# In every split-weight product, TensorE's terms with the high half come first and its wait for the low half moves to the last term

**Profiler page.** The page is one execution under the profiler, slowest core; times in us unless marked ns, Lnnn a source line. Parts: engine busy times, 40 slices in busy tenths (PEclk is TensorE's granted clock), DMA queues, the critical chain, the costliest instruction groups (busy, mean ns, idle before and its releaser), DMA issues.

```text
span 826.0 us, 9955 instructions
## 1 busy us (share of the span) xinstructions
PE 749.9 (91%) x3403; PEld 604.0 (73%) x3403; DVE 552.5 (67%) x600; ACT 418.8 (51%) x447; POOL 339.8 (41%) x215
## 2 busy tenths in 40 slices
PE   4999999999999999999459999999999999988994
PEld 3877977788877878887147777777777777766783
DVE  5859474553355513954648999899999999864635
ACT  6383633442333423113317777777677667754623
POOL 3250500002110017112116777677777777786211
PEclk9999989999889999999859999999999999988998
DMA  8731322223122265321927999999999999967102
GB/s 249 227 103 51 127 70 98 89 77 102 52 77 76 77 203 206 102 102 28 412 95 246 364 375 362 371 372 369 371 369 382 369 377 371 384 252 267 65 1 102
DMA packets 55880, 173.30 MB, mean 210 GB/s; under 512 B 6792, under 2 KB 25768, under 8 KB 43432
## 3 DMA queue, kind: packets, MB, share of 16 engines
q1 hardware_dynamic: 46040, 146.13, 47.3%
q10 hardware_dynamic: 6352, 14.16, 4.8%
q0 software_dynamic: 3456, 12.58, 4.3%
HBM read 156.08 MB, written 16.78 MB: 209 GB/s over the span
## 4 chain that ended last, share of the span: by engine, by line
PE 61%; DVE 15%; issue 11%; ACT 7%; DMA 3%; POOL 2%; SPq 0%; DVEq 0%; ACTq 0%; POOLq 0%
PE bank L1593 18%; PE bank L1595 17%; PE bank L1594 17%; ACT whi L878 4%; DVE wlo L1176 4%; PE bank L1793 2%; PE bank L1694 1%; DVE heT_lo L1496 1%; DVE xc L1251 1%; DMA raw<-in_w_in_dram 1%; PE bank L1692 1%; DVE he L1491 1%; PE bank L1705 1%; PE bank L1691 1%; PE bank L1759 1%
## 5 line engine op out<-in xcount | busy, mean ns | idle before, releaser
L737 POOL TENSOR_TENSOR wlo<-raw,whi 128x512 fp32r<-128x512 f32 x127 | 257.0, 2031 | 387.4 <-ACT whi L878 387.0
L1176 DVE TENSOR_TENSOR wlo<-raw,whi 128x1536 fp32r<-128x1536 f32 x127 | 295.7, 2337 | 90.6 <-ACT whi L878 83.2
L878 ACT ACTIVATE whi<-raw 128x2048 fp32r<-128x2048 f32 x127 | 243.7, 1920 | 115.5 <-PE bank L1595 109.8
L1593 PE MATMUL bank<-whi,XT_hi 128*128 128x512 f32 x256 | 104.6, 408 | 8.8 <-POOL wlo L737 6.5
L1593 PE MATMUL bank<-hT_hi,whi 128*128 128x512 f32 x256 | 106.4, 416 | 4.2 <-POOL wlo L737 4.2
L1594 PE MATMUL bank<-hT_lo,whi 128*128 128x512 f32 x256 | 104.4, 408 | 0.0
L1595 PE MATMUL bank<-hT_hi,wlo 128*128 128x512 f32 x256 | 104.1, 407 | 0.0
L1595 PE MATMUL bank<-whi,XT_lo 128*128 128x512 f32 x256 | 100.8, 394 | 0.0
L1594 PE MATMUL bank<-wlo,XT_hi 128*128 128x512 f32 x256 | 100.4, 392 | 0.0
L1593 PEld LDWEIGHTS bank<-whi,XT_hi 128*128 128x128 f32 x256 | 48.5, 189 | 26.3 <-issue 15.8
L1593 PEld LDWEIGHTS bank<-hT_hi,whi 128*128 128x128 f32 x256 | 51.2, 200 | 16.3 <-issue 5.0
(11 more groups left out here) (257 smaller groups left out, 1256.1 us busy)
## 6 DMA issues: line engine op xcount, KB each, us to landing
raw<-in_w_exp_gate_dram SPq DMA_DIRECT2D x32, 1024.0 KB, 7.2
raw<-in_w_exp_up_dram SPq DMA_DIRECT2D x32, 1024.0 KB, 7.3
raw<-in_w_exp_down_dram SPq DMA_DIRECT2D x32, 1024.0 KB, 6.9
raw<-in_w_in_dram SPq DMA_DIRECT2D x18, 1024.0 KB, 5.5
expert_out_scratch<-Y SPq DMA_DIRECT2D x16, 512.0 KB, 3.0
gates_scratch<-stage ACTq DMA_DIRECT2D x16, 256.0 KB, 2.4
raw<-in_w_out_dram SPq DMA_DIRECT2D x4, 1024.0 KB, 5.3
raw<-in_w_ple_gate_dram SPq DMA_DIRECT2D x4, 1024.0 KB, 11.3
```

The lines of the kernel that those rows point to most:

```text
L737: pool.tensor_tensor(wlo[c % SPLIT_SLOTS][:, DVE_COLS:], raw[raw_slot[c]][:, DVE_COLS:], whi[c % SPLIT_SLOTS][:, DVE_COLS:].bitcast(F32), ...
L878: act.activation(whi[c % SPLIT_SLOTS][:], raw[raw_slot[c]][:], copy).then_inc(hi_ready, 1)
L1176: dve.tensor_tensor(wlo[c % SPLIT_SLOTS][:, 0:DVE_COLS], raw[raw_slot[c]][:, 0:DVE_COLS], whi[c % SPLIT_SLOTS][:, 0:DVE_COLS].bitcast(F32) ...
L1593: pe.matmul(dst, lhs[0], rhs[0], start=first, stop=False)
```

**Old kernel.**

- median of three runs: 829.04 us (825.51, 829.04, 1075.03)
- span of the profiled execution: 826.0 us
- PE busy: 749.9 us (91%), 3403 matmuls
- VectorE busy: 552.5 us (67%)
- ScalarE busy: 418.8 us (51%)
- GpSimd busy: 339.8 us (41%)
- 470 to 740 us (experts): PE, VectorE, ScalarE, GpSimd busy: 252.7, 245.5, 191.7, 193.4 us of 270
- 470 to 740 us: share of the DMA engines, rate: 0.93, 364 GB/s
- 100 to 340 us: PE busy: 234.5 us of 240

**Computes.**

```python
def trunk(x, p, ...):
    h = rms_norm(x, norm_mix)
    q, k, v, xr, xg, gate_attn, gate_rnn = split(h @ w_in)              # w_in 1024 x 4608
    y_attn = stick_breaking_attention(q, k, v) @ w_attn_o               # 512 x 1024
    y_rnn = rg_lru_branch(xr, xg, ...) @ w_rnn_o                        # 512 x 1024
    x = x + (sigmoid(gate_attn) * y_attn + sigmoid(gate_rnn) * y_rnn) @ w_out
    h = rms_norm(x, norm_moe)
    for e in range(16):                                                 # top 2 of 16 for each token
        he = silu(h @ w_gate[e]) * (h @ w_up[e])                        # 1024 x 512 each
        y = y + combine[:, e:e + 1] * (he @ w_down[e])                  # 512 x 1024
    x = x + y
    x = x + sigmoid(rms_norm(x, norm_ple) @ w_ple_gate) * (p @ w_ple_proj)
    return rms_norm(x, norm_final)
```

**Change tried.** TensorE no longer waits for both halves of a chunk ahead of a product. It waits for the high half, issues for all slices the two matmuls that use it (high x high and the other operand's low part x high), then waits for the low half and issues the third matmul of all slices. Every weight product is changed in this way: the input projections, the two branch outputs, `w_out`, the experts and the two products of the embedding. The matmuls are the same in number and shape. The order of the other engines' programs is unchanged, and so is the end of a chunk's use. The diff, with its new helpers, the first kind of product and those of the experts:

```diff
@@ -1594,14 +1594,22 @@
                 pe.matmul(dst, lhs[0], rhs[1], start=False, stop=False)
                 return pe.matmul(dst, lhs[1], rhs[0], start=False, stop=last)
 
-            def chunk(c, k, it=0):
-
-                s = c % SPLIT_SLOTS
-                n = c + 1 + PER_IT * it
-                pe.wait_ge(hi_ready, n)
-                pe.wait_ge(lo_dve, n)
-                pe.wait_ge(lo_pool, n)
-                return [t[s][:].rearrange("p (k n) -> p k n", k=k) for t in (whi, wlo)]
+            def high(c, k, it=0):
+
+                pe.wait_ge(hi_ready, c + 1 + PER_IT * it)
+                return whi[c % SPLIT_SLOTS][:].rearrange("p (k n) -> p k n", k=k)
+
+            def low(c, k, it=0):
+
+                pe.wait_ge(lo_dve, c + 1 + PER_IT * it)
+                pe.wait_ge(lo_pool, c + 1 + PER_IT * it)
+                return wlo[c % SPLIT_SLOTS][:].rearrange("p (k n) -> p k n", k=k)
+
+            def two(dst, lhs, rhs, first):
+
+                pe.matmul(dst, lhs[0], rhs[0], start=first, stop=False)
+                a, b = (lhs[1], rhs[0]) if len(lhs) == 2 else (lhs[0], rhs[1])
+                return pe.matmul(dst, a, b, start=False, stop=False)
 
             def used(ins):
                 ins.then_inc(w_used, 1)
...
@@ -1627,13 +1635,16 @@
                         c, j = chunk_of[kind, job[1]], job[2]
                     else:
                         c, j = chunk_of[kind, job[1] // 2], job[1] % 2
-                    w = chunk(c, KD)
+                    w = high(c, KD)
                     b = wait_free(pe, job)
                     for k in range(KD):
                         if job == JOBS[0]:
                             wait_read(pe, ("hT", k))
-                        ins = mm3(b[:], [t[:, k, P * j:P * j + P] for t in w], [t[:, k, :] for t in hT],
-                                  k == 0, k == KD - 1)
+                        two(b[:], [w[:, k, P * j:P * j + P]], [t[:, k, :] for t in hT], k == 0)
+                    w = low(c, KD)
+                    for k in range(KD):
+                        ins = pe.matmul(b[:], w[:, k, P * j:P * j + P], hT_hi[:, k, :], start=False,
+                                        stop=(k == KD - 1))
                     ins.then_inc(full_of(job), 1)
                     if job == JOBS[0]:
...
@@ -1799,11 +1828,14 @@
                 for half in range(2):
                     if half == 1 and between:
                         between()
-                    w = chunk(c + half, 4, it)
+                    w = high(c + half, 4, it)
                     for k in range(4):
                         kk = 4 * half + k
-                        ins = mm3(b[:], [t[par][:, kk, :] for t in (XT_hi, XT_lo)], [t[:, k, :] for t in w],
-                                  kk == 0, kk == KD - 1)
+                        two(b[:], [t[par][:, kk, :] for t in (XT_hi, XT_lo)], [w[:, k, :]], kk == 0)
+                    w = low(c + half, 4, it)
+                    for k in range(4):
+                        kk = 4 * half + k
+                        ins = pe.matmul(b[:], XT_hi[par][:, kk, :], w[:, k, :], start=False, stop=(kk == KD - 1))
                     ins.then_inc(w_used, 1)
 
             def XT_done(key, it):
@@ -1836,12 +1868,18 @@
                 wait_read(pe, ("heT", par), it=it)
                 ys = [wait_free(pe, ("Y", par, n), it=it) for n in range(2)]
                 for half in range(2):
-                    w = chunk(c + 2 + half, 2, it)
+                    w = high(c + 2 + half, 2, it)
                     for k in range(2):
                         kk = 2 * half + k
                         for n in range(2):
-                            ins = mm3(ys[n][:], [t[:, kk, :] for t in (heT_hi, heT_lo)],
-                                      [t[:, k, HALF * n:HALF * n + HALF] for t in w], kk == 0, kk == KF - 1)
+                            two(ys[n][:], [t[:, kk, :] for t in (heT_hi, heT_lo)],
+                                [w[:, k, HALF * n:HALF * n + HALF]], kk == 0)
+                    w = low(c + 2 + half, 2, it)
+                    for k in range(2):
+                        kk = 2 * half + k
+                        for n in range(2):
+                            ins = pe.matmul(ys[n][:], heT_hi[:, kk, :], w[:, k, HALF * n:HALF * n + HALF],
+                                            start=False, stop=(kk == KF - 1))
                             if kk == KF - 1:
                                 ins.then_inc(full_of(("Y", par, n)), 1)
                     if half == 0:
...
```

More of the change, by code:

```diff
@@ L1645, in _ @@
                     _, g, j = job
-                    w = chunk(chunk_of["v", g], KD)
+                    c = chunk_of["v", g]
                     b = wait_free(pe, job)
@@ L1649, in _ @@
                         i = 2 * j + a
+                        w = high(c, KD)
                         for k in range(KD):
-                            ins = mm3(b[:, 256 * a:256 * a + 256], [t[:, k, P * i:P * i + P] for t in hT],
-                                      [t[:, k, :] for t in w], k == 0, k == KD - 1)
+                            two(b[:, 256 * a:256 * a + 256], [t[:, k, P * i:P * i + P] for t in hT],
+                                [w[:, k, :]], k == 0)
+                        w = low(c, KD)
+                        for k in range(KD):
+                            ins = pe.matmul(b[:, 256 * a:256 * a + 256], hT_hi[:, k, P * i:P * i + P], w[:, k, :],
+                                            start=False, stop=(k == KD - 1))
                     ins.then_inc(full_of(job), 1)
@@ L1655, in _ @@
                     m = job[1]
-                    w = chunk(chunk_of["ro", m // 4], 4)
+                    c = chunk_of["ro", m // 4]
+                    w = high(c, 4)
                     b = wait_free(pe, job)
@@ L1660, in _ @@
                     for k in range(4):
-                        ins = mm3(b[:], [t[:, k, P * (m % 4):P * (m % 4) + P] for t in w],
-                                  [t[:, k, :] for t in (r_hi, r_lo)], k == 0, k == 3)
+                        two(b[:], [w[:, k, P * (m % 4):P * (m % 4) + P]], [t[:, k, :] for t in (r_hi, r_lo)], k == 0)
+                    w = low(c, 4)
+                    for k in range(4):
+                        ins = pe.matmul(b[:], w[:, k, P * (m % 4):P * (m % 4) + P], r_hi[:, k, :], start=False,
+                                        stop=(k == 3))
                     ins.then_inc(full_of(job), 1)
@@ L1722, in _ @@
             for m in range(KD):
-                w = chunk(chunk_of["ao", m // 4], 4)
+                c = chunk_of["ao", m // 4]
+                w = high(c, 4)
                 b = wait_free(pe, ("ya", m))
                 for k in range(4):
-                    ins = mm3(b[:], [t[:, k, P * (m % 4):P * (m % 4) + P] for t in w],
-                              [t[:, k, :] for t in (o_hi, o_lo)], k == 0, k == 3)
+                    two(b[:], [w[:, k, P * (m % 4):P * (m % 4) + P]], [t[:, k, :] for t in (o_hi, o_lo)], k == 0)
+                w = low(c, 4)
+                for k in range(4):
+                    ins = pe.matmul(b[:], w[:, k, P * (m % 4):P * (m % 4) + P], o_hi[:, k, :], start=False,
+                                    stop=(k == 3))
                 ins.then_inc(full_of(("ya", m)), 1)
@@ L1731, in _ @@
                 for kh in range(2):
-                    w = chunk(chunk_of["wo", n, kh], 4)
+                    c = chunk_of["wo", n, kh]
                     for i in range(T):
                         key = ("x2", n, i)
+                        w = high(c, 4)
                         b = wait_free(pe, key) if kh == 0 else bank[banks.at[key][0]]
@@ L1738, in _ @@
                                 pe.wait_ge(merged_ready, 4 * kh + k + 1)
-                            ins = mm3(b[:], [t[:, 4 * kh + k, P * i:P * i + P] for t in (m_hi, m_lo)],
-                                      [t[:, k, :] for t in w], kh == 0 and k == 0, kh == 1 and k == 3)
+                            two(b[:], [t[:, 4 * kh + k, P * i:P * i + P] for t in (m_hi, m_lo)], [w[:, k, :]],
+                                kh == 0 and k == 0)
+                        w = low(c, 4)
+                        for k in range(4):
+                            ins = pe.matmul(b[:], m_hi[:, 4 * kh + k, P * i:P * i + P], w[:, k, :], start=False,
+                                            stop=(kh == 1 and k == 3))
                         if kh == 1:
@@ L1912, in _ @@
                 wait_read(pe, ("pT", k))
-            w = chunk(C_TAIL, KP)
             for i in range(T):
                 for n in range(2):
+                    w = high(C_TAIL, KP)
                     b = wait_free(pe, ("pp", i, n))
                     for k in range(KP):
-                        ins = mm3(b[:], [t[:, k, P * i:P * i + P] for t in (pT_hi, pT_lo)],
-                                  [t[:, k, HALF * n:HALF * n + HALF] for t in w], k == 0, k == KP - 1)
+                        two(b[:], [t[:, k, P * i:P * i + P] for t in (pT_hi, pT_lo)],
```

(16 more changed lines are left out.)

**Predicted.** TensorE was taken as the busiest engine, but not alone in setting the pace where the change acts. 829.0 - 1 (experts) - 1 (first product) = 827 us; with earlier times of 825.5 to 829.0, the forecast was 826.5 us, range 820 to 832.

**Effect.** New time over old: 1.0085, so slower.

The changed kernel takes 834.7 us (median of five runs, 833.7 to 835.9) against 827.9 us of the kernel before (median of five runs, two of them newer than the 829.0 us above): ratio 1.0085, 95% interval 1.006 to 1.011. One run of the kernel before took 1075 us; it counts as slow, and all ratios here are of fast runs. The profiled execution took 833.7 us with a span of 831.7 us.

What follows compares the result with a forecast made beforehand.

Steps and rivals of the forecast that it cites:

- the removed waits would come back as a wait for `heT_lo`: Experts: nearly all of the 6.5 us of waits for low halves returns as another wait, for heT_lo before the down product.
- 1 us of the 6.5 us of waits in the experts: Experts: of 22 waits for low halves, about 0.3 us each and 6.5 us together, 1 us was granted as gain.
- 0.5 us a step forecast: Experts: TensorE reaches the down product about 0.5 us earlier and waits for heT_lo 0.5 us longer.
- a gain of 1 us outside the experts: Very first product: it starts near 16.7 us instead of 17.50 but must wait for hT_lo too, gaining 1 us.
- the forecast of 23.6 us: Very first product: its end, after eight low terms of 0.23 us, at 23.6 us against about 24.6 before.
- The rival named in the prediction: Some 190 products: a second wait point breaks the matmul flow, 0.08 us each, adding 15 us: 842 us; no separate chance given.

**Why the prediction was right about the wait and wrong about the time.**

**The main cause.** The change makes TensorE arrive sooner at the down product of each expert step, where it must wait for `heT_lo`, the low half of the transposed hidden tile. VectorE makes that tile only behind a low half of 4.5 us, so it comes no sooner. TensorE's idle time in front of it grows from 10.7 to 25.6 us over 15 steps, 0.7 to 1.7 us each, and in four of the steps the granted clock falls to half (1.2 of 2.4 GHz) while the down product runs. Such a step takes 21.65 us where its neighbours take 20.0. The down product lies on the chain, so the 1.65 us count in full: 6.6 us of the 8.9 us that the experts lose. Two runs show it from both sides. With six useless matmuls in the idle gap of each step but the last the changed kernel went from 834.7 to 829.2 us, and no step was left above 19.85 us before the last two. With `heT_lo` moved ahead of the low half on VectorE it took 811.3 us. The other 2.3 us are smaller growths of the other steps, told below.

**Right: the removed waits would come back as a wait for `heT_lo`.** The prediction read from the chain that TensorE's waits for low halves lie in a stretch that the chain bypasses over ScalarE and VectorE. After the change the 6.5 us of waits for GpSimd in the experts are zero, and no step is shorter than before except the last, 16.3 against 16.7 us.

**Wrong: 1 us of the 6.5 us of waits in the experts was granted as a gain, with nothing on the other side.** This is the step that failed. The prediction took a longer idle time for free because the end of the wait does not move. It is not free for TensorE's clock, and the experts lost 8.9 us. The trace of before had a hint, in one product of the recurrent branch's output, where a wait of 2.03 us is followed by matmuls 0.43 us apart:

```profile
303.80 0.51 PE L1593 MATMUL bank<-r_hi,whi 128*128 128x512 f32 x1 [2.03 <-ACT yr L981]
304.11 0.63 PE L1594 MATMUL bank<-r_lo,whi 128*128 128x512 f32 x1
304.54 0.63 PE L1595 MATMUL bank<-r_hi,wlo 128*128 128x512 f32 x1
```

In the experts, their last step apart, a wait of 0.6 to 0.8 us a step left the clock whole; one of 1.8 us did not always. The growth was also underrated, 0.5 us a step forecast and 1.0 us measured. The forecast took the listed idle time of the waits for low halves. By start times one step of before spent 0.26 and 0.47 us on two of them, and the matmul behind each started 0.31 us later and not 0.23: 0.9 us together. Steps without a fall are 0.1 to 0.3 us longer after the change besides.

**Not foreseen: the down product's own order.** Its first output bank is now complete one matmul ahead of the end and not three. With up and gate in the old order and the down product in the new one, the odd-numbered steps took 20.0 us where they took 19.7, about 2 us in all.

**Neither shown nor refuted: a gain of 1 us outside the experts.** The forecast put it into the very first product, which must wait for the low half of `hT` anyway. With the old order kept in the experts alone the kernel took 827.9 us beside 828.3 of the kernel before, ratio 0.9989 (0.9966 to 1.0012): 1 us fits, and so does nothing. Three things move under that sum:

- The first product ended at 23.9 us after the change and at 24.7 before, but VectorE had also started on `hT_lo` 0.3 us sooner. Of the six profiled kernels with the new order in it, four ended it at 23.5 to 23.9 us and two at 25.2 and 25.4, later than before. The forecast left out the clock: the first matmuls start 0.43 us apart in both orders, and in those two the slow pace lasted until 22.2 us or later, in the four until 20.3 at most. That the ending came near the forecast of 23.6 us is in part luck.
- TensorE came to the first transposes of the experts at 423.9 and 424.4 us in the two profiled kernels with the old order outside the experts and at 419.1 to 422.7 in the six with the new one. So something is gained ahead of the experts, from 1.2 us up, and how much differs from one execution to another.
- Behind the last `heT_lo` the new order is slower: 90.5 us against 88.1 with the expert steps in the old order, and 89.9 against 87.3 with `heT_lo` ahead of the low half. In the first of these pairs a wait of TensorE for VectorE's `x` grew from 0.2 to 2.1 us. No run tells why.

**The rival named in the prediction fell.** A second wait point in each product was priced at up to 15 us. With the new order outside the experts, where half of the products are, nothing was lost in sum (ratio 0.9989), and in the trace of the changed kernel the matmuls run on 0.23 us apart across such a point.

**The clock.** The two pitches of this trace, 0.43 and 0.23 us for 512 columns, go with a granted clock near 0.5 (0.57 in the stretch shown, which the fall does not fill) and of 1.00. The Trainium skill, in "TensorE: Matmul & The Clock Gate", section "Wait — 56ns, not 53.3ns?", gives 426.7 and 215.7 ns for the same width; the slow one agrees, the fast one is 0.227 us here. The same page, section "A second HAM failure mode: psum-queue depth-cycling", describes a kernel in which short idle times between groups of matmuls make the clock swing between its two levels. Our trace agrees, with idle gaps of 1.8 us, though here each gap is a wait for VectorE.

**What stays open.** Up to the last step the gaps of the changed kernel are of two lengths: seven of 1.82 to 1.84 us, in the odd-numbered steps, and seven of 1.61 to 1.63, in the others. The clock fell after four of the longer ones and after none of the shorter. With only the down product in the old order it was the same: four falls after seven gaps of 1.8 to 2.0 us, none after seven of 1.5. Why four of seven, no run here tells. In the last step, where TensorE waits 2.5 us for `he` and then 1.5 for `heT_lo`, the clock falls too, and it does so in the kernel before as well, after 1.9 and 1.5 us. Nor does a fall need such a gap. Between 100 and 312 us of the kernel before the clock fell seven times, three times after a wait of 1.7 to 2.0 us and four times with TensorE listed as busy throughout.

**What to carry to other kernels.**

Find what the chain runs through before a wait is removed. If the stretch is bypassed, the removed wait is added to the next one, and a long idle gap of TensorE in front of a product on the chain can cost more than the waits did, because the product behind it may run at half clock. Look then at what the merged wait hangs on: here it was the place of one 0.7 us operation behind a 4.5 us one in VectorE's program, and with that moved the same change went from a loss of 7 us to a gain of 8 us.

**What the runs showed of the hardware.**

- Idle gaps of 0.6 to 0.8 us a step left TensorE's granted clock at 1.00 over 290 us of experts; gaps of 1.6 and 1.8 us in turn brought it to 0.98, with four falls, each after one of 1.8 us (445 to 735 us, without the last step). Work without use in the gap brought it back to 1.00.
- The low half on VectorE, 128 x 1536, took 1.76 us where it was shortest and 4.53 us where GpSimd gathered rows (2.32 us) and made two low halves beside it. That both engines slow each other down was not tested by itself.
